# Router and first gather of block 0 staggered under block 1, nine ring slots in the first turn, the embedding product moved to the last two expert pairs

### What is the reference?

```python
h = x                                            # 256 tokens, 1024 wide
n1 = rmsnorm(h, g_mix)
z = n1 @ w_in                                    # q, k, v | u, v | two branch gates
y_att = att.reshape(B, S, 256) @ w_att_out       # dilated attention, 12 heads
y_gm = spatial_gating(u, v) @ w_gmlp_out
merged = gates[:, :, 0] * y_att + gates[:, :, 1] * y_gm
h = h + merged @ w_out
# MoE: top 4 of 32 experts, tokens sorted to experts
hn = rmsnorm(h, g_moe)
gate, idx = softmax(top_k(hn @ w_router + b_router, 4))
gu = xe @ w_gate_up[e] + b_gate_up[e]            # xe: the rows of expert e; 1024 -> 2048
glu, lin = min(gu[:, :1024], 7), clip(gu[:, 1024:], -7, 7)
act = glu * sigmoid(1.702 * glu) * (lin + 1)
h = h + combine(gate * (act @ w_down[e] + b_down[e]))
ple_gate = sigmoid(rmsnorm(h, g_ple) @ w_ple_gate)
h = h + ple_gate * (p @ w_ple_proj)              # the per-layer embedding product
out = rmsnorm(h, g_final)
```

### What does the change do?

- The ring has nine slots. The first turn of expert loads uses all nine, in the order 5, 6, 7, 3, 4, 8, 0, 1, 2; from load 24 on the turn is over eight, and slot 2 is spare. Slot 8 holds scratch of the mixers and then a third buffer of split weights.
- `w_ple_proj` and `p` are no longer loaded in the mixers. They go into the spare slot, on the same queue, ahead of the loads of the last two pairs, and the embedding product is done in two halves ahead of these pairs.
- The order of the output projection is changed: block 0 runs ahead of block 1, and its addition, norm, router, top 4, ranks and its half of the first gather are issued in between while block 1 is projected or routed.
- `gain_moe` and `w_router` are loaded once the four merges are done (before: near the start); `gain_final` is loaded at the end.
- The first two pairs are unrolled out of the loop. In each pair the last down load is worked bank by bank, the evacuation of `ysb` is split in two, and so is the wait of the combine.

```diff
-RING = 8
+RING = 9
+TURN = 8
 
 RAW = 3
 SCRATCH = 6
 
-ORDER = [6, 7, 3, 4, 0, 1, 2, 5]
+ORDER = [5, 6, 7, 3, 4, 8, 0, 1, 2]
+TURNS = ORDER[6:8] + ORDER[0:6]
+SPARE = ORDER[8]
 PIECE = 2048
 LOADS = 12
 UPL = 8
 
-EMBED = [(1, 0, 6), (1, 1, 7), (0, 0, 1), (0, 1, 5)]
+EMBED = [(0, 0), (1, 0), (0, 1), (1, 1)]
...
-        pg_hi, pg_lo = split("pg_hi", [P, 2, PIECE]), split("pg_lo", [P, 2, PIECE])
-        until_moe.enter_context(nc.sbuf_tensor("loads", [P, SLOT], F32))
+        until_moe.enter_context(nc.sbuf_tensor("loads", [P, RAW, SLOT], F32))
         g_hi, g_lo = split("g_hi", [P, 6, T]), split("g_lo", [P, 6, T])
         a_hi, a_lo = split("a_hi", [P, 2, T]), split("a_lo", [P, 2, T])
+        until_moe.enter_context(nc.sbuf_tensor("heads", [P, SLOT], F32))
+        third_hi, third_lo = split("third_hi", [P, PIECE]), split("third_lo", [P, PIECE])
+    with ExitStack() as after_moe:
+        def ending(name, shape, dt=F32R):
+            return after_moe.enter_context(nc.sbuf_tensor(name, shape, dt))
+        ending("spare_slots", [P, RAW, SLOT], F32)
+        pg_lo1 = ending("pg_lo1", [P, 2, PIECE])
+        xq_hi, xq_lo = ending("xq_hi", [P, 2 * D]), ending("xq_lo", [P, 2 * D])
+        pg_split = [(ending("pg_hi0", [P, 2, PIECE]), ending("pg_lo0", [P, 2, PIECE])),
+                    (ending("pg_hi1", [P, 2, PIECE]), pg_lo1)]
...
-                if s == RAW + L_PP % RAW:
-                    sp.wait_ge(pp_done, 4)
-                elif RAW <= s < SCRATCH:
+                if s < RAW:
+                    sp.wait_ge(piece_done, len(pieces))
+                elif s < SCRATCH:
                     last = max(n for n in range(n_early) if n % RAW == s - RAW)
                     sp.wait_ge(lo_ready, first_piece[last + 1])
-                elif s >= SCRATCH:
+                elif s < SCRATCH + 2:
                     sp.wait_ge(piece_done, W_WO)
                 else:
-                    sp.wait_ge(piece_done, len(pieces))
+                    sp.wait_ge(piece_done, W_WO + 3)
             else:
-                sp.wait_ge(moe_free, k + 1)
+                sp.wait_ge(moe_free, TURN + k + 1 - RING)
...
-        with sp.Fori(1, n) as i:
+        with sp.Fori(1, before_end) as i:
             for k in range(2 * LOADS):
-                s = ORDER[k % RING]
                 sp.wait_ge(moe_free, i * (2 * LOADS) + (k + 1))
-                moe_load(s, k % LOADS, 2 * (i % (PAIRS // 2)) + k // LOADS)
+                moe_load(TURNS[k % TURN], k % LOADS, 2 * (i % (PAIRS // 2)) + k // LOADS)
+        sp.dma_start(wpp, a["w_ple_proj"][0].rearrange("(p c) n -> p c n", c=2)).then_inc(pp_in, 16)
+        sp.dma_start(pT, a["p"]).then_inc(pp_in, 16)
+        for k in range(2 * LOADS):
+            sp.wait_ge(moe_free, before_end * (2 * LOADS) + (k + 1))
+            moe_load(TURNS[k % TURN], k % LOADS, PAIRS - 2 + k // LOADS)
         for k in range(2):
             sp.wait_ge(moe_free, n * (2 * LOADS) + (k + 1))
-            sp.dma_start(ring[:, ORDER[k], :], w_pg[:, k * SLOT:(k + 1) * SLOT]).then_inc(ple_in[k], 16)
+            sp.dma_start(ring[:, TURNS[k], :], w_pg[:, k * SLOT:(k + 1) * SLOT]).then_inc(ple_in[k], 16)
+        sp.wait_ge(act_ready, n * 4)
+        sp.dma_start(gain_final, a["g_final"].partition_broadcast(P)).then_inc(gfin_in, 16)
...
+        pool.wait_ge(merged_ready, 4)
+        pool.dma_start(wr, a["w_router"][0].rearrange("(p c) e -> p c e", c=KC)).then_inc(small_in, 16)
+        pool.dma_start(gain_moe, a["g_moe"][0].partition_broadcast(P)).then_inc(gmoe_in, 16)
...
+            if p == W_WO + 2:
+                eng.wait_ge(merged_ready, 4)
+            elif p >= 2:
+                eng.wait_ge(piece_done, p - 2 if p == W_WO + 3 else p - 1)
...
+            eng.wait_ge(dn_half, pair + 1)
+            eng.activation(ysb[:, 0:BLKN], bank(4), ACT.Copy).then_inc(y_ready, 1)
+            eng.wait_ge(moe_free, pair * LOADS + (TURN + LOADS))
+            eng.activation(ysb[:, BLKN:], bank(5), ACT.Copy).then_inc(y_ready, 1)
...
+        low(W_WO)
+        merge(0)
+        merge(1)
+        merge(2)
+        merged_low(0)
+        merge(3)
         low(W_WO + 1)
+        merged_low(1)
         low(W_WO + 2)
         low(W_WO + 3)
...
+        highest(0)
+        first_rows(0)
+        second_normalised(0)
+        highest(1)
+        first_rows(1)
+        second_normalised(1)
...
+        eng.wait_ge(y_read, 6)
+        eng.wait_ge(mT_hi, 1)
+        eng.wait_ge(mT_ready, 1)
+        mixers_out(0, 0)
+        merged_transposed(1)
+        eng.wait_ge(mT_hi, 2)
+        eng.wait_ge(mT_ready, 2)
+        mixers_out(1, 0)
+        eng.wait_ge(y_read, 8)
+        eng.wait_ge(mT_hi, 4)
+        eng.wait_ge(mT_ready, 4)
+        mixers_out(0, 1)
+        mixers_out(2, 0)
+        mixers_out(1, 1)
+        mixers_out(3, 0)
+        mixers_out(2, 1)
...
+        h_transposed(0)
+        mixers_out(3, 1)
+        eng.wait_ge(small_in, 80)
+        eng.wait_ge(wr_ready, 1)
+        route_to(0)
+        h_transposed(1)
 
         eng.wait_ge(mask_ready, 1)
-        eng.matmul(bank(3)[:, 0:E], before, mask[:, 0, :], start=True, stop=True).then_inc(moe_free, RING)
-        eng.matmul(bank(3)[:, E:2 * E], ones[:, :], mask[:, 0, :], start=True, stop=False)
-        eng.matmul(bank(3)[:, E:2 * E], before, mask[:, 1, :], start=False, stop=True)
-        eng.matmul(bank(3)[:, 2 * E:3 * E], ones[:, :], mask[:, 0, :], start=True, stop=False)
-        eng.matmul(bank(3)[:, 2 * E:3 * E], ones[:, :], mask[:, 1, :], start=False, stop=True).then_inc(rank_done, 1)
+        eng.matmul(bank(0)[:, 0:E], before, mask[:, 0, :], start=True, stop=True).then_inc(rank_done, 1)
+        eng.matmul(bank(1)[:, 0:E], ones, mask[:, 0, :], start=True, stop=False).then_inc(moe_free, TURN)
+        eng.matmul(bank(5)[:, 0:E], ones, mask[:, 0, :], start=True, stop=False)
+        route_to(1)
+        def first_gather(b, k):
+            last = eng.matmul(bank(6 + k), sel[:, 0, b, :], xn[:, b, k * BLKN:(k + 1) * BLKN], start=b == 0,
+                              stop=b == TB - 1, skip_group_check=True)
+            if b:
+                last.then_inc(xg_done if k else xg_half, 1)
+        eng.wait_ge(first_sel, 1)
+        eng.wait_ge(xn_ready, 3)
+        eng.wait_ge(h_ready, 2)
+        first_gather(0, 0)
+        first_gather(0, 1)
+        eng.wait_ge(mask_ready, 2)
+        eng.matmul(bank(1)[:, 0:E], before, mask[:, 1, :], start=False, stop=True).then_inc(rank_done, 1)
+        eng.matmul(bank(5)[:, 0:E], ones, mask[:, 1, :], start=False, stop=True).then_inc(all_ranked, 1)
+        eng.wait_ge(first_sel, 2)
+        for k in range(NB):
+            eng.wait_ge(xn_ready, 4 + k)
+            first_gather(1, k)
...
+                if first:
+                    s = ORDER[k % RING]
+                    eng.wait_ge(moe_in[s], 16 * (k // RING + 1))
+                else:
+                    s = TURNS[k % TURN]
+                    earlier = len(range(ORDER.index(s), 2 * LOADS, RING)) - 2 * LOADS // TURN
+                    eng.wait_ge(moe_in[s], i * (16 * 2 * LOADS // TURN) + 16 * (earlier + k // TURN + 1))
...
+            w = arrived(LOADS - 1)
+            for k in range(NB):
+                for c in range(2):
+                    last = both(bank(4 + k), actT[:, 6 + c, :], w, c, k * BLKN, c == 1)
+                last.then_inc(*((moe_free, 1) if k else (dn_half, 1)))
...
+            expert_pair(0, q, False, True)
+        before_end = eng.value_load(count[0:1, 0:1], min_val=PAIRS // 2 - 1, max_val=PASSES * PAIRS // 2 - 1)
+        n = before_end + 1
+        with eng.Fori(1, before_end) as i:
             for q in range(2):
                 expert_pair(i, q, False)
+        eng.wait_ge(pp_in, 32)
         for q in range(2):
+            embed(2 * q)
+            embed(2 * q + 1)
+            q_read[0] = 2 * (q + 1)
             expert_pair(before_end, q, q == 1)
```

More of the change, by code:

```diff
@@ L104, in build @@
     xt = sb("xt", [P, 2 * D])
-    stage = sb("stage", [P, 3 * D])
+    stage = sb("stage", [P, 2 * D])
     work = sb("work", [P, 3 * D])
-    late = sb("late", [P, 1536])
+    late = sb("late", [P, 1280])
     bias = sb("bias", [3 * E, 3 * D], BF16)
     pick = sb("pick", [3 * E, PAIRS * P], BF16)
-    emb = sb("emb", [P, TB, D])
     const = sb("const", [P, CONSTS])
-    wr = sb("wr", [P, KC, E])
     rank_of = sb("rank_of", [P, TB, PASSES * E + 4])
@@ L136, in build @@
     prob = stage[:, 0:1536].rearrange("p (b g s) -> p b g s", b=2, g=GROUPS)
[L137 to L138 removed]
+    small = ring[:, SCRATCH + 2, :]
+    wsT = small[:, 0:1536].rearrange("p (g i) -> p g i", g=GMG)
+    gated = small[:, 1536:2048]
+    probT = small[:, 2048:3584].rearrange("p (q n) -> p q n", q=2)
+    vals = small[0:SLOTS_PER_GROUP, 2816:2816 + GROUPS * SKEW].rearrange("p (g u) -> p g u", g=GROUPS)
+    gain_moe = xt[:, 0:D]
     gain_final = work[:, 0:D]
[L140 removed]
+    wr = xt[:, D:D + KC * E].rearrange("p (c e) -> p c e", c=KC)
+    ones = late[:, 1152:1280]
```

(132 more changed lines are left out.)

168 lines of the change are left out of this document (69 added, 99 removed).

### Where does the old version spend its time?

How to read it: one execution, slowest core, us unless ns; L and a number is a source line. 1 busy time by engine, 2 the same in 40 slices (tenths; PEclk the granted TensorE clock), 3 DMA queues, 4 the chain that set the end, 5 groups by cost and what they waited for, 6 DMA issues and landing times.

```text
span 1199.7 us, 12257 instructions
## 1 busy us (share of the span) xinstructions
PE 1095.4 (91%) x5040; PEld 505.4 (42%) x5040; DVE 291.5 (24%) x386; ACT 233.1 (19%) x291; POOL 30.8 (3%) x38
## 2 busy tenths in 40 slices
PE   6999998999999999999998989999989898989887
PEld 5987887733333333323232323232323232323235
DVE  4456575502111111111111111111202020202025
ACT  4554733311011010101010101020102010101033
POOL 2400010000000000000000000000000000000001
PEclk9999999999999999999999999999999999999999
DMA  9952446789999999999999999999999999999971
GB/s 312 302 211 106 158 166 264 306 358 429 428 427 429 428 428 429 428 428 429 429 428 429 428 428 428 429 429 429 428 428 428 428 429 429 429 427 428 427 325 53
DMA packets 37300, 449.46 MB, mean 375 GB/s; under 512 B 4191, under 2 KB 7931, under 8 KB 10556
## 3 DMA queue, kind: packets, MB, share of 16 engines
q1 hardware_dynamic: 35536, 444.10, 88.7%
q0 software_dynamic: 784, 2.65, 0.7%
q10 hardware_dynamic: 956, 2.36, 0.6%
HBM read 448.03 MB, written 1.07 MB: 374 GB/s over the span
## 4 chain that ended last, share of the span: by engine, by line
PE 54%; DMA 35%; DVE 8%; issue 2%; ACT 1%; DVEq 0%; SPq 0%; POOLq 0%; POOL 0%; ACTq 0%
DMA ring<-in_w_moe 34%; PE ps L1288 29%; PE ps L1005 6%; PE ps L1007 5%; PE ps L1006 5%; DVE work L948 2%; DVE work L944 2%; DVE work L943 1%; PE ps L1337 1%; PE ps L1260 1%; PE ps L1315 1%; DVE stage L952 1%; DMA ring<-in_w_in 1%; PE ps L1079 1%; PE ps L1320 1%
## 5 line engine op out<-in xcount | busy, mean ns | idle before, releaser
L1288 PE MATMUL ps<-ring,xt 128*64 128x512 f32 x2048 | 453.3, 595 | 47.6 <-DMA ring<-in_w_moe 47.5
L1288 PEld LDWEIGHTS ps<-ring,xt 128*64 128x64 f32 x2048 | 141.8, 137 | 351.9 <-issue 263.0
L1288 PE MATMUL ps<-ring,stage 128*64 128x512 f32 x1024 | 224.3, 596 | 0.0
L1288 PEld LDWEIGHTS ps<-ring,stage 128*64 128x64 f32 x1024 | 72.2, 137 | 145.2 <-issue 145.2
L943 DVE TENSOR_SCALAR work<-ps 128x512 f32<-128x512 f32 x32 | 22.0, 687 | 457.2 <-PE ps L1288 457.2
L628 ACT ACTIVATE work<-work 128x512 f32<-128x512 f32 x32 | 20.2, 630 | 578.8 <-DVE work L943 578.8
L957 DVE TENSOR_TENSOR h<-h,ps 128x1024 f32<-128x1024 f32 x32 | 39.1, 1221 | 326.2 <-PE ps L1337 326.2
L710 DVE TENSOR_TENSOR w_lo<-ring,w_hi 128x2048 fp32r<-128x2048 f32 x31 | 74.0, 2388 | 60.4 <-ACT w_hi L459 60.4
L1005 PE MATMUL ps<-w_hi,x_hi 128*128 128x512 f32 (+1 forms) x192 | 75.3, 392 | 3.7 <-ACT x_hi L574 3.2
L1337 PE MATMUL ps<-stage,late 128*128 128x512 f32 x128 | 58.7, 601 | 18.8 <-issue 17.6
L1007 PE MATMUL ps<-w_lo,x_hi 128*128 128x512 f32 (+1 forms) x192 | 73.8, 385 | 0.0
(11 more groups left out here) (176 smaller groups left out, 733.4 us busy)
## 6 DMA issues: line engine op xcount, KB each, us to landing
ring<-in_w_moe SPq DMA_DIRECT2D x192, 2048.0 KB, 31.5
ring<-in_w_in SPq DMA_DIRECT2D x10, 2048.0 KB, 7.9
ring<-in_w_out SPq DMA_DIRECT2D x2, 2048.0 KB, 7.7
ring<-in_w_ple_gate SPq DMA_DIRECT2D x2, 2048.0 KB, 35.6
ring<-in_w_in SPq DMA_DIRECT2D x3, 1024.0 KB, 10.1
ring<-in_w_gmlp_out SPq DMA_DIRECT2D x1, 2048.0 KB, 7.8
ring<-by_dist SPq DMA_DIRECT2D x1, 1536.0 KB, 12.9
h<-in_x SPq DMA_DIRECT2D x2, 512.0 KB, 5.0
```

The costliest lines, as they stand in the source:

```text
L1288: last = eng.matmul(o[r, :], x[:, r], w[:, e, cw, n0:n0 + BLKN], start=False, stop=stop, skip_group_check=True)
```

### How fast was the old version?

| what | value |
|---|---|
| median of three runs | 1201.83 us |
| the profiled execution, its own time | 1201.51 us |
| the profiled execution, its span | 1199.7 us |
| TensorE busy | 1095.4 us (91%) |
| VectorE busy | 291.5 us (24%) |
| ScalarE busy | 233.1 us (19%) |
| moved by DMA over the span | 449.46 MB, mean 375 GB/s |
| `ring<-in_w_moe` issues | 192 of 2048 KB, 31.5 us from issue to landing |
| last-ending chain: TensorE, DMA, VectorE | 54%, 35%, 8% |

### What did the forecast say?

The expert stage was taken as bound by the weight stream. Load 9 landing 14 us sooner, less 3.1 for embedding bytes, plus 0.5 in the tail, gave 11 to 12 us of 1201.8: 1190.5 us, range 1184 to 1197.

### Faster or slower?

Run time stayed within half a per cent, down by 0.44%.

The median went from 1201.83 us (7 runs, 1199.27 to 1204.62) to 1196.23 us (7 runs, 1194.65 to 1198.92): 5.6 us faster, a ratio of 0.9956 with a 95% interval of 0.9942 to 0.9970. About half of the forecast gain came.

A forecast was written before the change was run, and what follows sets the result against it.

The forecast's parts named there:

- What bounds the stage: Expert stage: bound by the weight stream at 428 GB/s; TensorE has slack, so only when the stream becomes continuous counts.
- More loads under way at the end of the projection: End of output projection, about 223 to 225 us: six loads instead of four under way, load 9 landing near 244.5 us.
- The first expert matmul near 238 us: Start of expert stage: two 3.52 us embedding blocks and half the routing leave the way, moving it from 246.21 us.
- The way to a slower kernel: Router: late weights and gain queue behind expert loads, router some 15 us late, end near 1208 us; slower: 0.04.
- The 14 us of the earlier landing: Start of the expert stream: load 9 lands near 244.5 us instead of about 258.4 us, 14 us sooner.
- the sum: Whole kernel: 14 less 3.1 plus 0.5, 11 to 12 us of 1201.8 saved; loads counted back at 4.9 us each.
- The embedding's bytes, 3.1 us: Full expert stream: the embedding's operands, 1.31 MB, now travel inside it and cost 3.1 us at 428 GB/s.
- TensorE's slack: Last two pairs: embedding matmuls take under 4 us in each, inside TensorE's slack of some 5 us.
- A saving of 0.5 us in the tail: Tail of the kernel: the split last evacuation saves about 0.5 us.

The follow-up runs named there:

- second profile of the changed kernel: Profiled execution of the changed kernel run again unaltered, with the kernel before on the same chip: median 1197.38 us (9 runs), ratio to before 0.9959.
- the third: Profiled execution of the unaltered changed kernel run as control for the ninth load held back, on the same chip: 1197.35 us (10 runs), ratio to before 0.9960.

### Why was the prediction half right?

Forecast were 1190.5 us, 11 to 12 us fewer; measured were 1196.2 us, 5.6 us fewer. The main cause is that the first expert matmul began at 243.5 us and not near 238, so that the stream of weights stood still with all nine slots full.

**What bounds the stage: right.** The forecast said that the expert stage is bound by the stream of weights and that only the moment at which the stream becomes continuous counts. The steady stage moves 428 GB/s before and after; with the ninth load held back and nothing else altered, DMA stood still 2.4 us longer and the kernel took 3.7 us more.

**More loads under way at the end of the projection: right.** Six loads instead of four were forecast there, and the ninth landed near 244.5 us. The DMA share is 1.00 from 205 to 241 us, and the bytes of the nine are through at about 243.8 us (0.70 of the stretch from 241 to 245). A load counts as landed when the last of the 16 increments of its semaphore has come; the ninth had its first at 243.8 us and its last at 246.3 us, so it landed 1.8 us later than forecast.

**The first expert matmul near 238 us, early enough to free a slot before the ninth load has landed: wrong, and this is the step that failed.** It began at 243.5 to 244.0 us in three traces, 2.2 to 2.7 us sooner than before instead of 8. The nine slots were full and the stream stood still for 4.0 to 4.3 us, as long as the 4.4 us before. This is the largest single part of what the gain lacks: with the first gather left out, the first expert matmul came at 238.5 us, the standstill fell to 0.7 us, and the kernel took 1195.1 us instead of 1197.4. Of the 5.5 us by which the matmul was late, up to 4.0 are the clock: the forecast took the embedding's matmuls as work that merely leaves the way. With them gone the clock fell to 0.50 before the gather, whose eight matmuls took 7.5 us instead of 3.5. With filler matmuls, 448 columns wide, ahead of each block's routing the clock stayed at 1.00, and the first expert matmul came 2.3 us sooner in spite of their own 3.3 us on TensorE; from the end of block 1's router matmuls to the first expert matmul it was 7.7 us instead of 11.3. That wide matmuls there keep the clock up is shown by this; that the embedding's did so before is inferred from it, since no run puts them back alone. The rest goes with routing that did not leave the way: the last router matmul ended at 231.2 us before and at 232.2 us in the changed kernel, and both halves of the gather stand behind it.

**The way to a slower kernel, late router weights: didn't come.** The forecast feared that they would queue behind the expert loads and start the router some 15 us late. They landed 6.4 us after their issue, and the first router matmul ran at 225.6 us, right behind the projection.

**The 14 us of the earlier landing: mis-sized by that step.** The stream was 7.4 us ahead where 14 were forecast. The landings in the traces, each by the last increment of its semaphore, split the other 6.6. The ninth load landed at 246.3 us, 1.8 us late. The tenth landed 8.4 us after it instead of 4.9, 3.5 us more: this is what the standstill cost. Its slot came free at 247.2 us, when the first expert load had been consumed, and it landed 7.6 us after its issue. The last 1.1 us are an error of the sum: counted back at 4.9 us a load, the ninth load before the change lands at 258.4 us, but it landed at 257.5 us, and an interval of 6.0 us instead of 4.9 came behind it, between loads 10 and 11. The changed kernel has such an interval too (6.1 us, between loads 12 and 13), so nothing of it was won. The three make 6.4 of the 6.6 us.

**The embedding's bytes, 3.1 us: right.** With the embedding left out the last two pairs took 118.8 us instead of 122.1, 3.3 us less. In the trace of the changed kernel the load behind the embedding's operands lands 8.06 us after the one ahead of them instead of 4.9, 3.2 us more. That its matmuls fit into TensorE's slack was right too.

**A saving of 0.5 us in the tail: didn't come.** From the wait for load 188, the last up load of the last pair, to the end it is 65.1 us, against 64.9 before. The gate's first split follows the last down matmul 0.9 us sooner, but the transposes of the last pair took 1.71 us instead of 1.05, at a clock of 0.59 between 1138 and 1142 us, and the last down stage 15.19 us instead of 14.96. This part varies with the clock: in the second profile of the changed kernel, where the clock was 1.00 again from 1143 us, the last down stage took 13.88 us and the tail 63.7 us, in the third, from 1146 us, 15.21 and 65.1 us. With one trace of the kernel before, whether the split saves anything stays open.

**Not in the sum: 1.3 us in the last two pairs.** They take 118.8 us even without the embedding, 117.5 before. Between 1000 and 1125 us the queue of the weights moved 53.46 MB before and 53.46 MB without the embedding, so no bytes are missing; the lost time lies between loads 176 and 180. The Trainium skill, page "DMA: Bandwidth & Descriptors", section "Why a DMA increments its semaphore by 16 and not by 1", says that up to 16 DMA engines work on a transfer, that they finish independently, and that all have to be done before it counts as landed. The trace agrees: the 16 increments of one load come over 2.1 us. At load 178 of the changed kernel the last of them follows the one before it by 0.03 us. At load 179 it follows by 1.55 us, and at loads 180 and 181 by 1.4 us, while the other fifteen keep their interval of 4.9 us. So one of the 16 engines fell back and stayed back, and every later load counted as landed that much later. The same step stands in the two other profiles of the changed kernel and in the one without the embedding (1.2 to 1.3 us, at load 180); without the first gather it comes in two smaller ones, at loads 180 and 186. What set the engine back is not shown by an experiment, but the trace has a candidate: a fetch of instructions, 16 KB that hold one DMA engine for 1.06 us, began at 1085.9 us, between the landings of loads 178 (1081.6) and 179 (1088.0). Without the embedding one began at 1081.8 us, and load 180 is the late one there. Before, a fetch at 1080.5 us goes with a fall-back of 1.5 us too, but of an engine that was 1.7 us ahead of the last, and no load was late. Whether a fetch costs anything would then depend on which engine it meets.

The sum by the traces is 7.4 less 3.3 less 1.3, 2.8 us; the spans of the profiled executions differ by 2.6 us (1199.7 to 1197.1 us). The medians show 4.4 to 5.6 us. The difference goes with TensorE's clock: the profiled executions of the changed kernel had a mean of 0.987 to 0.989, where its executions take 1198.9 us in the median, against 1195.8 us at 0.990 to 0.993. Two variants have the shorter fall in this stage in their traces, but in which stage the faster executions of the changed kernel win it no trace shows.

**What the gain is made of.** The ninth slot: with its load held back and all else kept, the kernel took 1201.03 us against 1197.35, and 1202.06 before. What the kernel with the ninth load held back still has, a first expert matmul 4.1 us sooner than before, pays for the embedding's bytes and the late engine, and no more.

### What carries over to other kernels?

In a kernel bound by a stream through a ring, find the moment when the ring first fills and the moment when its first slot is freed; another slot is worth up to one load (3.7 us of 4.9 here) as long as the second comes later, and a faster path to the first consumer only if it closes that same gap. When work is moved away from a serial stretch of small instructions, ask whether it kept TensorE's clock up: the matmuls behind it may pay double, here 7.5 us instead of 3.5. Bytes moved out of a stage with idle DMA into a saturated one cost their full time, here 3.1 us for 1.31 MB.

### What did the runs show of the hardware?

- TensorE was busy for 3.3 to 4.0 of every 4 us between 225 and 233 us and its clock still fell from 1.00 to 0.50; the work was 32-column matmuls and 128-column transposes. Two pairs of 448-column matmuls, 3.3 us in all, kept it at 1.00.
- The fall had two lengths, until 241 us in three profiles of the changed kernel and at most until 237 us in those of the two variants without the embedding and with the ninth load held back, whose TensorE work in this stretch is the same.
- The load stream kept 427 to 429 GB/s for 900 us. The Trainium skill, page "DMA: Bandwidth & Descriptors", section "Where 436 GB/s comes from", works out 435.2 GB/s from the ports into SBUF; the 428 GB/s of the trace lie 1.7% under it.
- A 2 MB load that was issued after the full stream had run dry, or nearly so, landed 7.6 to 7.9 us after its issue in seven traces, where in the full stream a load landed every 4.9 us.
- One of the 16 DMA engines can fall back by 1.2 to 1.4 us behind the others and stay back; every later load then counts as landed that much later, though the queue moves as many bytes (53.46 MB in 125 us with and without it).
